# Query sums of squares with one-hot columns as the stationary operand, in a fused pooling and gated-delta-rule layer

## The edit

The four key jobs stay. A query job now loads 32 columns of `hot`, of which column h alone is one, and moves the 128 squares of each chunk; chunk c writes to rows 32c to 32c + 31 of one bank, and the four heads add up in it, so that row 32c + h holds the sums of head h. VectorE copies that bank to `qrow` after its convolution of tile 9, TensorE transposes it after tile 10, and VectorE copies the sums to `ssb`. One bank is held from t = 6 to t = 10, and the turn of the others goes around it. GpSimd waits for the key sums first and for the query sums only ahead of `odb`. To make room, `cin` now shares its memory with `sdec`.

```diff
-        if t >= SUMS and t - SUMS < 8:
+        if t >= SUMS and t - SUMS < H:
             jobs.append(("ss", t - SUMS))
+        if t == SUMS + H:
+            jobs.append(("qr", 0))
+        if t == SUMS + 2 * H:
+            jobs.append(("qt", 0))
...
+            nc.vector.memset(hot[:], 0.0).then_inc(s_hot, 1)
+            dve.wait_ge(s_hot, 1)
+            nc.vector.memset(hot[:, H - 1:H], 1.0)
...
+            def query_rows(it):
+
+                dve.wait_ge(*job["ss"](it, 7))
+                nc.vector.tensor_copy(qrow[:], bank("qr")[:, 0:C]).then_inc(qr_f.sem, 1)
+
+            def query_sums(it):
+
+                dve.wait_ge(*job["qt"](it, 0))
+                nc.vector.tensor_copy(ssb[:, H:2 * H], bank("qt")[:, 0:C].rearrange("p (c x) -> p x c", x=BS)[:, 0:H]
+                                      ).then_inc(qt_f.sem, 1)
...
-                    if SUMS <= t < SUMS + 8:
+                    if SUMS <= t < SUMS + H:
                         stat(it, t - SUMS)
+                    if t == SUMS + 2 * H - 1:
+                        query_rows(it)
+                    if t == SUMS + 2 * H:
+                        query_sums(it)
...
-                pool.wait_ge(*ss_ev(it, 7))
+                pool.wait_ge(*ss_ev(it, H - 1))
...
                 pool.wait_ge(*o_n(it, -1))
+                pool.wait_ge(*qt_f(it, 0))
...
-                    if SUMS <= t < SUMS + 8:
+                    if SUMS <= t < SUMS + H:
...
+                    if SUMS + H <= t < SUMS + 2 * H:
+
+                        n = t - SUMS
+                        h = n - H
+                        if h == 0:
+                            bank_free(pe, it, "qr")
+                        pe.wait_ge(*sq(it, n))
+                        for c in range(NC):
+                            mm = nc.tensor.matmul(bank("qr")[c * BS:(c + 1) * BS, 0:C], hot[:, H - 1 - h:H - 1 - h + BS],
+                                                  tmpa[:, n % 2, c * C:(c + 1) * C], start=(h == 0), stop=(h == H - 1))
+                        mm.then_inc(job["ss"].sem, 1)
+                    if t == SUMS + 2 * H:
+
+                        bank_free(pe, it, "qt", 0, (qr_f, 0))
+                        nc.tensor.transpose(bank("qt")[:, 0:C], qrow[:], ident[:]).then_inc(job["qt"].sem, 1)
```

More of the change, by code:

```diff
@@ L224, in psum_jobs @@
     early = jobs.index(("out", 0))
-    banks = [n % BANKS for n in range(early)]
+    banks, turn, held = [], 0, None
+    for kind, _ in jobs[:early]:
+        turn += turn % BANKS == held
+        banks.append(turn % BANKS)
+        held = {"qr": turn % BANKS, "qt": None}.get(kind, held)
+        turn += 1
     turn = 0
@@ L367, in layer_kernel @@
         stmp = over("stmp", rv_, 0, [P, 144])
+        qrow = over("qrow", rv_, KB, [P, C])
         rp = region("region_p", 4 * KB)
@@ L376, in layer_kernel @@
         st = sb("st", [P, H, C])
-        sdec = sb("sdec", [P, H, C])
+        rs = region("region_s", 2 * KB)
+        sdec = over("sdec", rs, 0, [P, H, C])
+        cin = over("cin", rs, 0, [P, KT, 1 + NS])
         hs2 = sb("hs2", [P, KT, 2 * NS], F32R)
@@ L385, in layer_kernel @@
         ident = sb("ident", [P, P])
+        hot = sb("hot", [P, H - 1 + BS])
         upper = sb("upper", [P, P])
@@ L399, in layer_kernel @@
         ftab = sb("ftab", [P, NG, 16])
-        cin = sb("cin", [P, KT, 1 + NS])
         mod = sb("mod", [P, 16, 1 + NS])
@@ L547, in layer_kernel @@
         sq = event("sq", 8)
-        ss_ev = event("ss_ev", 8)
+        ss_ev, qr_f, qt_f = event("ss_ev", H), event("qr_f", 1), event("qt_f", 1)
         g_c, g_y, g_b, g_sp, g_g, g_h, g_r, g_x, gc_f, g_d, k_1, k_2, b_f, bke_f = chain(
@@ L576, in layer_kernel @@
         h_hi, h_lo = event("h_hi", 8), event("h_lo", 8)
-        per_job = {"gates": 1, "gt": 1, "gc": 1, "ss": 8, "pool": 4, "w": NC * NL, "xx": NC * (NL - 1), "yy": NC * NL,
+        per_job = {"gates": 1, "gt": 1, "gc": 1, "ss": 8, "qt": 1, "pool": 4, "w": NC * NL, "xx": NC * (NL - 1), "yy": NC * NL,
                    "out": 4, "xf": 8}
@@ L580, in layer_kernel @@
                if kind not in FIRST_JOBS}
-        reader = {"gates": [g_c], "gt": [g_y, g_t], "gc": [gc_f], "ss": [ss_ev], "pool": [ya_f], "kt": [kt_f], "vt": [rv_f],
+        reader = {"gates": [g_c], "gt": [g_y, g_t], "gc": [gc_f], "ss": [ss_ev], "qr": [qr_f], "qt": [qt_f], "pool": [ya_f], "kt": [kt_f], "vt": [rv_f],
                   "gb": [d_1], "kk": [lt_f], "qk": [mt_f], "w": [w_f], "xx": [x_l], "yy": [y_l],
@@ L594, in layer_kernel @@
         out_sem = sem("out_sem")
+        s_hot = sem("s_hot")
         pool_held, pe_held = sem("pool_held"), sem("pe_held")
@@ L1101, in _ @@
             enter(PROLOGUE)
-            for ev in (hist_in, hist_out, conv_a, conv, ss_ev, g_c, g_y, g_sp, g_g, g_b, g_h, g_r, g_x, gc_f, g_d, k_1, k_2, b_f, bke_f, z_f, pooled_f, ya_f,
+            for ev in (hist_in, hist_out, conv_a, conv, ss_ev, qr_f, qt_f, g_c, g_y, g_sp, g_g, g_b, g_h, g_r, g_x, gc_f, g_d, k_1, k_2, b_f, bke_f, z_f, pooled_f, ya_f,
                        rv_f, d_1, d_2, d_b, lt_f, mt_f, y_0, x_0, lb_f, sub_f, yx_f, y_l, x_l, w_f, r_f, ao_f, ve_f, s_f, o_f, o_n, o_s, yb_f,
@@ L1866, in block_of @@
                         pool.wait_ge(*s_f(it, sc - 1))
+                        if it == 0 and sc == 0:
+                            pool.wait_ge(s_gate, 2)
                         nc.gpsimd.tensor_tensor(sdec[:], st[:], bc(eg[:, 1, sc]), ALU.mult).then_inc(sdec_f.sem, 1)
```

## The program it belongs to

```python
def l2_normalize(x):
    return x * lax.rsqrt(jnp.sum(x * x, axis=-1, keepdims=True) + EPS)
...
q, k, v = (a.reshape(B, T, N_HEADS_B, HEAD_DIM) for a in jnp.split(qkv_c, 3, axis=-1))
q = l2_normalize(q) * (HEAD_DIM ** -0.5)
k = l2_normalize(k)
```

## Where the time went without the edit

| what | value |
|---|---|
| median of 3 runs | 1127.9 us |
| the profiled execution: its own time, its span | 1130.27 us, 1128.5 us |
| TensorE matmul busy | 1094.9 us (97%) |
| VectorE busy | 656.2 us (58%) |
| ScalarE busy | 357.8 us (32%) |
| GpSimd busy | 224.5 us (20%) |
| sums of squares, matmul records (L2193) | 256, median 250 ns |
| TensorE's wait for VectorE at 256.50 us (L1626) | 4.6 us |
| mean granted TensorE clock, whole span, and from 230 to 262 us | 0.987, and 0.91 |

### Its profile

The page is one execution under the profiler, slowest core; times in us unless marked ns, Lnnn a source line. Parts: engine busy times, 40 slices in busy tenths (PEclk is TensorE's granted clock), DMA queues, the critical chain, the costliest instruction groups (busy, mean ns, idle before and its releaser), DMA issues.

```text
span 1128.5 us, 16426 instructions
## 1 busy us (share of the span) xinstructions
PE 1094.9 (97%) x6088; PEld 880.0 (78%) x6088; DVE 656.2 (58%) x1350; ACT 357.8 (32%) x713; POOL 224.5 (20%) x226
## 2 busy tenths in 40 slices
PE   7999999998999999999999999999999999999995
PEld 1578667877878888887878888887878888888774
DVE  1569885557436795465356784565255765455554
ACT  2356321232634521132424511143325421012201
POOL 1333443553410011331000012240000010343100
PEclk9989998998999999999999999999999999999998
DMA  9577556334666554323647553224673343222265
GB/s 365 199 275 263 215 183 255 132 112 154 235 255 224 191 182 150 113 75 113 240 162 266 181 188 121 76 84 160 242 275 150 113 149 112 76 76 76 82 243 188
DMA packets 44962, 196.07 MB, mean 174 GB/s; under 512 B 8858, under 2 KB 9626, under 8 KB 27348
## 3 DMA queue, kind: packets, MB, share of 16 engines
q1 hardware_dynamic: 44884, 195.03, 47.6%
HBM read 150.20 MB, written 44.81 MB: 173 GB/s over the span
## 4 chain that ended last, share of the span: by engine, by line
PE 67%; DVE 1%; issue 1%; POOL 0%; DVEq 0%; ACT 0%; POOLq 0%
PE acc L2007 12%; PE acc L2009 11%; PE acc L2008 11%; PE ring L2049 11%; PE ring L2036 2%; PE ring L2037 2%; PE ring L2038 2%; PE acc L2036 2%; PE acc L2038 2%; PE acc L2037 2%; PE ring L2193 2%; PE ring L2056 1%; PE ring L2065 1%; PE ring L2066 1%; PE ring L2224 1%
## 5 line engine op out<-in xcount | busy, mean ns | idle before, releaser
L2007 PE MATMUL acc<-hhi,wsl 128*128 128x512 f32 x768 | 317.1, 413 | 1.0 <-DVE y L1302 1.0
L2009 PE MATMUL acc<-hhi,wsl 128*128 128x512 f32 x768 | 302.3, 394 | 0.0
L2008 PE MATMUL acc<-hlo,wsl 128*128 128x512 f32 x768 | 301.4, 392 | 0.0
L2007 PEld LDWEIGHTS acc<-hhi,wsl 128*128 128x128 f32 x768 | 145.9, 190 | 32.7 <-issue 5.1
L2009 PEld LDWEIGHTS acc<-hhi,wsl 128*128 128x128 f32 x768 | 145.3, 189 | 32.1
L2008 PEld LDWEIGHTS acc<-hlo,wsl 128*128 128x128 f32 x768 | 146.1, 190 | 27.1 <-issue 1.4
L1189 DVE SCALAR_TENSOR_TENSOR cacc<-raw,cw,cacc 128x512 f32<-128x512 f32 x144 | 113.7, 790 | 5.1
L1793 POOL TENSOR_TENSOR wsl<-wraw,wsl 128x512 fp32r<-128x512 f32 x64 | 87.5, 1383 | 144.9 <-ACT wsl L873 144.7
L902 ACT ACTIVATE raw<-acc 128x512 f32<-128x512 f32 x48 | 28.6, 596 | 165.0 <-PE acc L2009 164.9
L1097 DVE TENSOR_TENSOR hlo<-htmp,hhi 128x512 fp32r<-128x512 f32 x32 | 22.2, 693 | 62.2 <-ACT hhi L847 61.9
L1186 DVE TENSOR_SCALAR cacc<-raw,cw 128x512 f32<-128x512 f32 x48 | 23.5, 490 | 57.0 <-ACT raw L902 54.7
(11 more groups left out here) (304 smaller groups left out, 1870.5 us busy)
## 6 DMA issues: line engine op xcount, KB each, us to landing
wsl<-kept_w SPq DMA_DIRECT2D x96, 1024.0 KB, 4.8
kept_w<-wsl SPq DMA_DIRECT2D x32, 1024.0 KB, 6.3
wraw<-in_w SPq DMA_DIRECT2D x64, 256.0 KB, 3.6
wada<-in_w_ada SPq DMA_DIRECT2D x8, 1024.0 KB, 13.0
xb<-in_x SPq DMA_DIRECT2D x16, 512.0 KB, 6.2
xres<-in_x SPq DMA_DIRECT2D x16, 512.0 KB, 5.7
out_y<-ytok SPq DMA_DIRECT2D x16, 512.0 KB, 8.2
wada<-in_w_ada SPq DMA_DIRECT2D x16, 256.0 KB, 5.0
```

What stands on the lines that cost most here:

```text
L2007: nc.tensor.matmul(acc[t % 2][:], w[:, 0, k], hi[:, k], start=(k == 0), stop=False)
L2008: nc.tensor.matmul(acc[t % 2][:], w[:, 0, k], lo[:, k], start=False, stop=False)
L2009: last = nc.tensor.matmul(acc[t % 2][:], w[:, 1, k], hi[:, k], start=False, stop=(k == KT - 1))
```

## Measured

The kernel now needs 0.76% more time.

The changed kernel takes 1134.99 us (median of 6 runs, 1132.95 to 1137.32) against 1125.75 us for the kernel before (6 runs, 1123.59 to 1127.96). The ratio is 1.0076, with a 95% interval from 1.0058 to 1.0094.

What follows compares the result with a forecast made beforehand. TensorE, busy 97% of the span, was taken to bound the kernel. Terms 7.5 + 0.3 + 1.5 + 0.4 + 0.4 - 1 gave about 9 us more: 1136.5 us, range 1129 to 1142.

Steps and rivals of the forecast that it cites:

- The wait in the first block: After tile 10, TensorE waits for VectorE's copy to `qrow`, from 128.8 to about 136.3 us: 7.5 us.
- It is on the path: First block: the wait is not slack, as VectorE itself waits 3.32 us at 154.60 for TensorE's tile 12; both shift.
- The rival: First block's stall mostly paid back at TensorE's later 4.56 us wait; without clock drop 1130 us; within 0.5% had chance 0.24.
- A clock drop behind it: Behind the first block's stall, a clock drop may add 1 to 2 us; 1.5 in the sum.
- A query job: Column groups overlapping in part: 0.55 us a job instead of 0.80 us, 4 us won over 16 query jobs.
- The turn: TensorE's four transposes of `qrow`, behind tile 10, cost about 0.3 us each.
- The time saved earlier in the first block goes into the wait: First block: what the cheaper query jobs save before the turn is lost in TensorE's wait for VectorE's copy.
- a loss of 0.4 us each: Second block: gain eaten at the turn, about 0.4 us added; the same expected of the third.
- The fourth block keeps 1 us: Only the fourth block keeps some 1 us of the gain.
- TensorE sits idle almost only at the start: Whole kernel: TensorE is busy for 97% of the span, with its idle time almost only at the start.

## Looking back

### Why the prediction was right, and where its terms were off

The main cause is one wait. In the changed kernel TensorE, which works through its list in order, comes to the turn, its transpose of the query sums, after tile 10 of a block's projection, and needs a copy that VectorE makes only behind its convolution of tile 9. In the first of the four blocks VectorE is a substitution and a convolution behind; TensorE stands still for 7.69 us. When TensorE transposed a constant instead of that copy and nothing else was changed, the kernel took 1119.98 us; when the kernel before was given the wait alone, without the new sums, it took 1136.51 us; with VectorE's copy one step earlier it took 1119.80 us. The changed kernel takes 1134.99 us and the kernel before about 1125.7 us. The time forecast was 1136.5 us, slower, about 9 us above the kernel before. That the rise measured, 9.2 us, meets it so closely is partly luck: terms were missed in both directions, and those read from the traces do not add up to all of it.

Point by point:

- *The wait in the first block, forecast at 7.5 us.* It held: 7.69 us of idle time, and 7.99 us more from tile 10 to tile 11, the turn included. That it could be read before from two rows, TensorE at tile 11 at 128.83 us and VectorE at its last sum copy at 135.97 us, is the useful part. The size agrees in part by luck: the forecast meant how much later tile 11 starts than before, and counted from tile 6 that is 6.7 us (33.14 us before, 39.82 after).
- *It is on the path, as VectorE waits for TensorE a little later.* This held. VectorE's wait for tile 12 went from 3.32 to 13.07 us, and TensorE's later wait for VectorE, 4.56 us before, stayed at 4.5 us. The rival, that the stall is paid back there, did not come about.
- *A clock drop behind it, forecast at 1 to 2 us.* There was one, and it was larger: the granted clock was 0.51 for 4.9 us and cost 2.35 us from tile 11 to tile 12. With the wait filled by spare matmuls the clock stayed at 1.00 there and 2.24 us of that came back. The Trainium skill, "TensorE: Matmul & The Clock Gate", section "Why this matters for your kernels", advises against longer idle gaps of TensorE between matmuls, as they put the clock back to half; the 7.69 us here agree. Behind the wait of 1.08 us in the second block the clock stayed at 1.00.
- *A query job, estimated at 0.55 us in the new form, 4 us won in all.* This was mis-sized: from its start to the next matmul it takes 0.36 us, 0.45 us with the longer gap ahead of it, and four jobs win 1.31 to 1.42 us in a block, 0.33 to 0.36 us each and about 5.5 us over all 16. The products overlap well: 8 records of 0.285 us follow one another within 0.42 us. The Trainium skill, "TensorE: Matmul & The Clock Gate", section "Measured speedup vs the span model", gives 2.38 times for three column groups with 32 stationary and 512 moving columns. Here the step from about 0.9 us for four products with 128 stationary columns to 0.36 or 0.45 us is 2.0 to 2.5 times with four groups, which is of that order, though 128 columns move here.
- *The turn, forecast at 0.3 us.* It costs about 0.1 us: 5.64 instead of 5.56 us from tile 10 to 11 where nothing waits.
- *The time saved earlier in the first block goes into the wait.* This step failed. Most of the 1.31 us stayed won, as VectorE came earlier too: counted from the start of tile 6, its copy begins at 39.36 us instead of 40.28, so 0.9 us earlier. VectorE no longer makes three small copies on the way and gets its tiles earlier; which of the two gave it was not separated. In the second and third block the forecast was a loss of 0.4 us each; measured were 1.4 us won, 1.34 lost in a wait of 1.1 us, and 0.1 behind it, about nothing.
- *The fourth block keeps 1 us.* It kept 1.2 us: 1.38 won over the four query jobs, 0.15 lost after them.
- *TensorE sits idle almost only at the start.* This was misread, though no term hangs on it: of the 33.6 us outside its matmuls before, 8.8 lie in the first 50 us, 5.0 from 240 to 270 us and 11.5 after its last matmul.

The terms read from the traces sum to 9.0 (first block, 7.99 + 2.35 - 1.31), 0.0, 0.0 and -1.2 us. The second and third block's ends are 0.8 us shorter each in every kernel with the new sums, which was not followed. The sum is then about +6.3 us. Two more differences go with the new sums: the first tile begins 0.8 us later (44.05 instead of 43.25 us; 43.66 to 44.00 in the three other kernels with the new sums, 43.20 in the kernel before with the wait), and what stands behind the start of the last projection tile takes 0.3 to 0.4 us more; their causes were not followed either. That makes about +7.4 us, and 9.2 us was measured. What remains, some 2 us, was not settled; half-clock stretches that come in some executions and not in others are of that size, such as the one at 856 us in the profile after, which cost 1.65 us.

### What to carry to other kernels

Here a round trip between two engines that both work in order cost what the slower list was behind, not what its instructions take. Before a step is moved to another engine and back, read in the trace when each engine gets to the two ends: the lag here was 7 us for a copy of 0.28 us. If the trip is needed, place the handover in the other engine's list ahead of its long work; that single move was worth 15 us here, and only then did the cheaper matmuls show.

### What the runs showed of the hardware

Small float32 products whose outputs lie in four different groups of 32 partitions overlap on TensorE, although each takes all 128 input partitions. The timelines of the weight loads show a job of the new form in the changed kernel and one of the old form in the kernel before:

```profile
381.88 0.16 PEld L2238 LDWEIGHTS ring<-tmpa,hot 128*32 128x32 f32 x8 [0.35 <-issue]
```

```profile
384.66 1.08 PEld L2193 LDWEIGHTS ring<-ones,tmpa 128*128 128x128 f32 x8
```

Eight loads of 32 columns, 0.108 us each, were out within 0.16 us, and the job of four products took 0.36 us. The same number of records with 128 stationary and 128 moving columns, one after another, took about 0.9 us: two such jobs of the kernel before start at 385.69 us, and the next matmul starts at 387.48. How much of that is due to the four groups and how much to the shorter loads is not shown, as no run changed one of them alone.

A wait of TensorE can cost more than its length: 7.69 us of standing still drew a further 2.35 us at half clock, and spare matmuls in the gap, which left the delay as it was, saved 2.24 of them. Behind a wait of 1.08 us in the second block the clock stayed at 1.00.
